# A hybrid encoder kernel: two opening tiles computed by feature halves, with six weight buffers

**Profiler page.** One profiled execution on the slowest core, in us unless ns is written; L12 is line 12 of the kernel. 1 busy time (PEld: TensorE's weight loads), 2 busy tenths in 40 slices (PEclk: granted clock), 3 DMA queues, 4 the chain that ended last, 5 costly groups with the idle time before them and its releaser, 6 DMA issues.

```text
span 1807.0 us, 32092 instructions
## 1 busy us (share of the span) xinstructions
PE 1774.4 (98%) x10220; PEld 1475.6 (82%) x10220; DVE 1127.4 (62%) x2493; ACT 554.9 (31%) x1968; POOL 114.2 (6%) x278
## 2 busy tenths in 40 slices
PE   5999999999999999999999999999999999999998
PEld 2788888888888888888878888888888888888886
DVE  3765566655665566656766656656656666566566
ACT  3321222212222222212344434434333334344342
POOL 1000000000000000000000000000000000000000
PEclk8999999999999999999999999999999999999999
DMA  9666555554555555555766565565565665655655
GB/s 373 205 174 173 162 131 150 130 147 130 142 149 126 140 128 152 134 131 133 226 179 178 161 186 162 152 194 146 159 190 146 172 173 149 186 161 152 194 138 152
DMA packets 488563, 296.67 MB, mean 164 GB/s; under 512 B 348650, under 2 KB 423610, under 8 KB 487492
## 3 DMA queue, kind: packets, MB, share of 16 engines
q1 hardware_dynamic: 488516, 296.08, 59.1%
HBM read 174.27 MB, written 121.71 MB: 164 GB/s over the span
## 4 chain that ended last, share of the span: by engine, by line
PE 92%; issue 2%; DMA 2%; DVE 2%; SPq 1%; ACT 1%; POOL 0%; DVEq 0%; POOLq 0%; ACTq 0%
PE bank L1418 80%; PE bank L1625 2%; PE bank L1595 2%; PE bank L1518 2%; PE bank L1516 2%; PE bank L1510 2%; PE bank L1504 2%; DVE wl L321 1%; SPq L526 1%; DMA aqk_scratch<-aqk_row 1%; DMA g_scratch<-a_gate 0%; DMA hf<-h_scratch 0%; DMA a_gate<-g_scratch 0%; SPq L438 0%; ACT p_in L824 0%
## 5 line engine op out<-in xcount | busy, mean ns | idle before, releaser
L1418 PE MATMUL bank<-wh,hh 128*128 128x512 f32 x1592 | 398.4, 392 | 5.7 <-DVE hh L1148 2.7
L1418 PE MATMUL bank<-wh,hl 128*128 128x512 f32 x1592 | 393.0, 389 | 0.0
L1418 PE MATMUL bank<-wl,hh 128*128 128x512 f32 x1592 | 392.2, 388 | 0.7 <-DVE wl L321 0.7
L1418 PEld LDWEIGHTS bank<-wh,hl 128*128 128x128 f32 x1592 | 298.5, 188 | 62.0 <-issue 0.4
L1418 PEld LDWEIGHTS bank<-wl,hh 128*128 128x128 f32 x1592 | 297.9, 188 | 62.6 <-DVE wl L321 1.1
L1418 PEld LDWEIGHTS bank<-wh,hh 128*128 128x128 f32 x1592 | 293.5, 188 | 66.7 <-issue 7.1
L748 ACT ACTIVATE hf<-xn,tiny_a 128x128 f32<-128x128 f32 (+1 forms) x248 | 98.6, 480 | 355.3 <-DVE xn L982 355.3
L1418 PE MATMUL bank<-wh,yh 128*128 128x512 f32 x528 | 131.5, 390 | 0.0
L1418 PE MATMUL bank<-wh,yl 128*128 128x512 f32 x528 | 131.3, 390 | 0.0
L1418 PE MATMUL bank<-wl,yh 128*128 128x512 f32 x528 | 131.1, 389 | 0.0
L1418 PEld LDWEIGHTS bank<-wh,yl 128*128 128x128 f32 x528 | 98.9, 188 | 21.2 <-issue 0.7
(11 more groups left out here) (167 smaller groups left out, 2330.0 us busy)
## 6 DMA issues: line engine op xcount, KB each, us to landing
xt<-in_x_prompt SPq DMA_DIRECT2D x64, 512.0 KB, 3.8
p_scratch<-p_in SPq DMA_DIRECT2D x264, 96.0 KB, 1.8
p_in<-p_scratch SPq DMA_DIRECT2D x66, 384.0 KB, 3.4
h_scratch<-hf SPq DMA_DIRECT2D x33, 512.0 KB, 2.9
hf<-h_scratch SPq DMA_DIRECT2D x33, 512.0 KB, 4.9
out<-xt SPq DMA_DIRECT2D x32, 512.0 KB, 4.4
xn_scratch<-xn SPq DMA_DIRECT2D x31, 512.0 KB, 2.9
xp<-xn_scratch SPq DMA_DIRECT2D x124, 128.0 KB, 2.9
```

The costliest lines, as they stand in the source:

```text
L1418: ins = mm(out, a[:, k, :], b[:, k, :], start=first and n == part[0] and k == chunks[0], stop=last and n == part[-1] and k == chunks[-1])
```

**Starting point.**

| what | value |
| --- | --- |
| time, median of 3 runs (lowest to highest) | 1809.46 us (1807.83 to 1811.37) |
| time of the profiled execution, and its span | 1808.83 us, 1807.0 us |
| TensorE (PE) busy | 1774.4 us, 98% of the span |
| VectorE (DVE) busy | 1127.4 us, 62% |
| ScalarE (ACT) busy | 554.9 us, 31% |
| PE busy in the first 10 us slices from 0 to 70 us | 1.57, 6.12, 5.18, 6.75, 9.35, 9.81, 8.88 us |

**Task.**

```python
mod = silu(c) @ w_ada + b_ada                      # (1, 3072)
shift, scale, gate = split(mod, 3)
h = rmsnorm(x, norm_g) * (1 + scale) + shift       # (rows, 1024)
rq, rk, rv, rg, aq, ak, av, ag = split(h @ w_in)   # w_in: (1024, 3328)
rq = rope(rq, pos);  rk = rope(rk, pos) * RET_DK ** -0.5
r_out, r_state = retention in chunks(rq, rk, rv)   # state carried from chunk to chunk
r_out = head_norm(r_out) * silu(rg)
a_out = sliding window attention with sinks(aq, ak, av) * silu(ag)
x = x + gate * (concat(r_out, a_out) @ w_out)
y = rmsnorm(x, final_g)
```

**Modification.** Features are taken in two halves (0 to 511 and 512 to 1023). The `w_ada` pieces now each hold one feature half of shift and scale, and the order of the loads is: `w_ada` for half 0, `w_in` rows of half 0 for groups 0 and 1, `w_ada` for half 1, `w_in` rows of half 0 for groups 2 and 3, `w_in` rows of half 1 for all groups. Eight row tiles of phase A now share their memory with two further weight buffers. Tiles 0 and 1 have PSUM banks of their own for their groups, so that partial sums of both tiles stay open; x of tile 1 is loaded into another buffer and need not wait for tile 0's. TensorE does groups 0 and 1 of both tiles over half 0, then groups 2 and 3 of tile 0 over half 0, then half 1 of tile 0's four groups and of tile 1's first two, the retention of tile 0, and tile 1's last two groups whole. VectorE rotates tile 1's queries and keys ahead of its other work of that slot, its keys are sent off for their turn through DRAM ahead of the other transfers of the slot, and h of tile 2 is turned and split earlier. The number of matmuls of the projection is unchanged.

```diff
+        stage45 = sb("stage45", [P, 2, 2048], F32, phase_a)
+        q_row, k_row, q_t, v_row = (stage45[:, 0, n * COLS:(n + 1) * COLS] for n in range(4))
+        v_dec, r_gate, r_out, state_s = (stage45[:, 1, n * COLS:(n + 1) * COLS] for n in range(4))
...
-        stages = [stage01[:, 0], stage01[:, 1], stage23[:, 0], stage23[:, 1]]
+        stages = [stage01[:, 0], stage01[:, 1], stage23[:, 0], stage23[:, 1], stage45[:, 0], stage45[:, 1]]
...
+        x_banks = (xb0, xb1), (qs_b, ky_b)
+        hf_first = [hf, xp[:, :].rearrange("p (k r) -> p k r", k=KC)]
...
-        pieces = [("ada", w_ada_k[:, k, 0:2 * D]) for k in range(KC)]
-        pieces += [("w", w_in_k[:, 4 * s:4 * s + 4, off:off + COLS], g, 4 * s)
-                   for g, off in enumerate((OFF_RQ, OFF_RK, OFF_RV, OFF_RG)) for s in range(2)]
+        w_ada_h = w_ada_k[:, :, 0:2 * D].rearrange("p k (m h c) -> p k m h c", m=2, h=2)
+        ada_halves = [[("ada", [w_ada_h[:, k, :, h, :] for k in (2 * s, 2 * s + 1)]) for s in range(4)] for h in range(2)]
+        w_halves = [[("w", w_in_k[:, 4 * h:4 * h + 4, off:off + COLS], g, 4 * h)
+                     for g, off in enumerate((OFF_RQ, OFF_RK, OFF_RV, OFF_RG))] for h in range(2)]
+        pieces = ada_halves[0] + w_halves[0][0:2] + ada_halves[1] + w_halves[0][2:4] + w_halves[1]
+        FIRST_ADA, FIRST_W = ((0, 1, 2, 3), (6, 7, 8, 9)), ((4, 5, 10, 11), (12, 13, 14, 15))
+        FIRST_GATE = len(pieces)
...
+        slot_of, turn_of, turns = [], [], [0] * 6
+        early_slots = (0, 1, 2, 3, 4, 5, 0, 1, 2, 3, 4, 5, 0, 1, 2, 3, 0, 1, 2, 3)
...
+        def z_bank(i, t, g):
+
+            if static(i) and t <= 1:
+                return ((za0, za1, xb0, qs_b), (ky_b, xb1, za0, za1))[t][g]
+            return (za0, za1)[g % 2]
+
+        def swap_of(i, t):
+
+            return (upd_b, xb0)[t] if static(i) and t <= 1 else xb1
...
-            for n in range(4, FIRST_W + 2):
-                load_piece(sp, n)
-            sp.wait_ge(xn_done, 1)
-            sp.dma_start(xt0[:, :], x_prompt[P:2 * P, :]).then_inc(x_loaded, 16)
-            for n in range(FIRST_W + 2, FIRST_W + 4):
+                for h in range(2):
+                    sp.dma_start(bias_rows[64 + 32 * j + 2:64 + 32 * j + 3, h * KV:(h + 1) * KV],
+                                 norm_g[:, h * COLS + j * KV:h * COLS + (j + 1) * KV]).then_inc(mod_loaded, 16)
+            load_piece(sp, 4)
+            sp.dma_start(xp[:, :], x_prompt[P:2 * P, :]).then_inc(x1_loaded, 16)
+            for n in range(5, 12):
                 load_piece(sp, n)
             sp.dma_start(rope[:, :], rope_tab[0]).then_inc(rope_loaded, 16)
             sp.dma_start(decay[:, :], decay_tab).then_inc(tab_loaded, 16)
             sp.dma_start(qdec[:, :], qdec_tab.partition_broadcast(P)).then_inc(tab_loaded, 16)
             sp.dma_start(vdec, vdec_tab).then_inc(tab_loaded, 16)
-            for n in range(FIRST_W + 4, FIRST_GATE):
+            for n in range(12, FIRST_GATE):
                 load_piece(sp, n)
+            sp.wait_ge(xn_done, 1)
+            sp.dma_start(xt0[:, :], x_prompt[2 * P:3 * P, :]).then_inc(x_loaded, 16)
...
+                if static(i) and t == 1:
+                    key_trip(i, t)
+                    next_rope(t)
...
+                    src = xp[:, :] if static(i) and t == 0 else hf[:, :, :].rearrange("p k r -> p (k r)")
+                    sp.dma_start(h_dram[t + 1], src).then_inc(h_stored, 16)
+                    if static(i) and t == 0:
+                        next_rope(t)
+                        sp.wait_ge(xn_done, 3)
+                        sp.dma_start(xn_dram[2], xn[:, :]).then_inc(xn_stored, 16)
+                        sp.wait_ge(xn_stored, 16)
+                        sp.wait_ge(h_stored, 16 * 2)
+                        sp.wait_ge(lo_done, 2)
+                        load_blocks(xp, xn_dram[2], xp_loaded)
+                    if not static(i) or t >= 2:
...
+            def evacuate(t):
+
+                act.wait_ge(x_transposed, t + 1)
+                for half in range(2):
+                    last = nc.scalar.activation(hf_first[t][:, 4 * half:4 * half + 4, :].rearrange("p k r -> p (k r)"),
+                                                x_banks[t][half][:, :], ACT.Copy)
+                last.then_inc(x_evacuated, 1)
+
+            def modulate_second(half):
+
+                act.wait_ge(mod_ready, half + 1)
+                act.wait_ge(x_evacuated, 2)
+                for k in range(4 * half, 4 * half + 4):
+                    last = nc.scalar.activation(hf_first[1][:, k, :], hf_first[1][:, k, :], ACT.Identity,
+                                                bias=h_shift[:, k, 0:1], scale=h_scale[:, k, 0:1])
+                if half == 0:
+                    last.then_inc(h1_front, 1)
                 else:
-                    wait(act, x_turned, t - 1)
+                    last.then_inc(h_done, 2)
...
             square(0, 0)
-            split_hi(act, FIRST_W)
-            act.wait_ge(mod_ready, 1)
-            modulate(0, 0, chunks=range(KC // 2, KC))
-            split_hi(act, FIRST_W + 1)
+            evacuate(0)
+            split_hi(act, FIRST_W[0][0])
             square(0, 1)
-            for n in range(FIRST_W + 2, FIRST_W + 4):
+            split_hi(act, FIRST_W[0][1])
+            evacuate(1)
+            modulate_second(0)
+            for n in FIRST_W[0][2:4] + FIRST_W[1][0:2]:
                 split_hi(act, n)
+            modulate_second(1)
+            for n in FIRST_W[1][2:4]:
+                split_hi(act, n)
+            square(1, 0)
...
                     wait(dve, s_ready, t - 1)
                     V.transpose(k_t[:, :], k_in).then_inc(kt_done, 1)
-                if more and not (static(i) and t == 0):
+                early = static(i) and t == 1
...
+                if more and not early:
                     normalise(*nxt)
+                if early:
+                    rotate_queries(i, t)
                 if back:
                     wait(dve, s_ready, t)
                     wait(dve, out_ready, t - 1)
                     V.tensor_tensor(s_t[:, :], qs_b[:, :], decay[:, :], ALU.mult).then_inc(st_done, 1)
-                if front:
-                    wait(dve, za_ready, 4 * t + 1)
-                    wait(dve, rope_loaded, 16 * (t + 1))
-                    wait(dve, q_turned, t)
-                    wait(dve, k_done, t)
-                    rotate(t, za0, q_row, zq_read, q_mul, q_done)
+                if early:
+                    rotate_keys(i, t)
...
+            def modulate_first(h):
+
+                dve.wait_ge(mod_ready, h + 1)
+                dve.wait_ge(x_evacuated, 1)
+                for k in range(4 * h, 4 * h + 4):
+                    last = V.tensor_scalar(hf[:, k, :], hf[:, k, :], h_scale[:, k, 0:1], h_shift[:, k, 0:1], ALU.mult, ALU.add)
+                last.then_inc(h_front, 1)
+                dve.wait_ge(h_front, h + 1)
+
+            def split_half(t, h):
+
+                ks = slice(4 * h, 4 * h + 4)
+                hi_sem, lo_sem = ((hi_front, lo_front), (hi_done, lo_done))[h]
+                V.tensor_copy(hhs[t][:, ks, :], hf_first[t][:, ks, :]).then_inc(hi_sem, 1)
+                dve.wait_ge(hi_sem, t + 1)
+                V.tensor_tensor(hls[t][:, ks, :], hf_first[t][:, ks, :], hhs[t][:, ks, :].bitcast(F32),
+                                ALU.subtract).then_inc(lo_sem, 1)
...
-            for n in range(FIRST_W, FIRST_W + 2):
+            modulation(0)
+            modulate_first(0)
+            split_half(0, 0)
+            split_lo(dve, FIRST_W[0][0])
+            normalise(0, 1)
+            split_lo(dve, FIRST_W[0][1])
+            dve.wait_ge(h1_front, 1)
+            split_half(1, 0)
+            modulation(1)
+            for n in FIRST_W[0][2:4]:
                 split_lo(dve, n)
-            normalise(0, 1)
-            for n in range(FIRST_W + 2, FIRST_W + 4):
+            modulate_first(1)
+            split_half(0, 1)
+            for n in FIRST_W[1][0:3]:
                 split_lo(dve, n)
+            rotate_queries(0, 0)
+            split_lo(dve, FIRST_W[1][3])
+            dve.wait_ge(h_done, 2)
+            split_half(1, 1)
+            rotate_keys(0, 0)
+            normalise(1, 0)
+            dve.wait_ge(tab_loaded, 48)
+            decay_values(0, 0)
+            gate_values(0, 0)
+            dve.wait_ge(q_turned, 1)
+            V.tensor_tensor(q_t[:, :], turned_banks(0)[0][:, :], qdec[:, :], ALU.mult).then_inc(qt_done, 1)
+            dve.wait_ge(state_loaded, 16)
+            for h in range(RH):
+                V.tensor_scalar(state_s[:, h * DK:(h + 1) * DK], state_s[:, h * DK:(h + 1) * DK],
+                                GAMMA[h] ** -HALF, None, ALU.mult)
...
+            def ada(h, s):
+
+                n = FIRST_ADA[h][s]
+                arrived(pe, n)
+                for kk in range(2):
+                    k = 2 * s + kk
+                    for j in range(4):
```

(142 more changed lines are left out.)

257 lines of the change are left out of this document (98 added, 159 removed).

**Predicted.** TensorE, 98% busy, sets the time; only the opening, limited by loads, has idle time. 6.7 us less work behind the last split, minus 1.3 us new waits, gains 5.4 us: 1804.0 us, 1800.5 to 1808.5 in 8 cases of 10.

**Effect.** New time over old: 1.0018, so close to no change.

The changed kernel takes 1812.03 us (median of 16 runs, 1809.59 to 1815.61), the kernel before 1808.33 us beside it (16 runs, 1807.22 to 1812.34). The ratio is 1.0018 with a 95% interval of 1.001 to 1.0026: slower by about 0.2%, where I had forecast 1804.0 us. The profiled execution took 1813.52 us with a span of 1811.7 us, so it lies 1.5 us above its median; the profiled execution of before lay 0.5 us above its own.

A forecast was written before the change was run, and what follows sets the result against it.

The forecast's parts named there:

- 5.4 us less: Whole kernel: gain left after 6.7 us less TensorE work behind the last low split and 1.3 us off for new waits.
- the work that moves: Opening: half 0 of tile 1's groups 0 and 1, 24 matmuls at 0.227 us each, done while the loads run.
- 27.9 us of TensorE work: Behind the last low split: 100 matmuls 22.7 us, two row transposes 1.7 us, tile 0's retention about 3.5 us; before, 34.6.
- the two transposes of rows: TensorE work remaining behind the last low split, put at 1.7 us.
- the last split at the same time: Opening: same 16 MB through full DMA engines, so last weights and their low split near 57.6 us (53.09 + 4.49).
- 1.3 us for all new waits: Opening: taken off the gain for tile 0's rotation between its last splits and its retention waiting for queries, both on VectorE.
- the way to the other side: Opening: early matmuls at clock 0.71, or weight pieces 10 to 15 asked late, last weights 10 us later; kernel 1814 us.
- the rotation ahead of the last split: VectorE, opening: rotation between tile 0's last splits delays them; part of the 1.3 us for new waits.
- the retention of tile 0: Opening: now waits for its queries on VectorE, part of the 1.3 us; its own TensorE work about 3.5 us.
- 6.7 us less work behind the split: TensorE work from the last low split to the end of tile 2's first group: 27.9 us instead of 34.6.

**Why the prediction was wrong.**

**The main cause of the loss.** I forecast 1804.0 us, 5.4 us less than the 1809.46 us measured until then; the changed kernel takes 1812.03 us against 1808.33 us before. It is the order of the transfers behind the opening. Tile 1's rotated queries go through DRAM, and the change lets three loads be issued ahead of their store: 1 MB of gate weights, four bias rows and 0.5 MB of x. The store took 6.42 us, VectorE, which works in order, stood 1.87 us, the values behind it came late, and TensorE waited 2.54 us. With only these loads moved behind the round trips the store took 3.02 us, TensorE's wait was 0.58 us, and the kernel took 1808.65 us, the time of before (ratio 1.0000, 0.999 to 1.001). On the order in which one queue works the Trainium skill, in its page "DMA: Bandwidth & Descriptors", section "Queues, rings and completion order", says that each DMA engine takes the descriptors of a queue in ring order. The store of 0.25 MB behind 1.5 MB of loads agrees with it, 6.42 us against 3.02. Where the late store costs the time differs: in a second profile of the changed kernel tile 1's retention began at 91.47 us, before the 92.23 of the kernel before, and the loss fell in tile 2's slot.

**Right: the work that moves.** I said that 24 matmuls of tile 1 would be done while the loads run, and that 27.9 us of TensorE work would remain after the last low split. From the end of that split (60.58 us) to the retention of tile 1 (93.37 us) it took 32.8 us, and the difference of 4.9 us is idle and slow time: 0.78 us before the retention of tile 0 for ScalarE's copy of the keys, 2.54 us for the values, and about 1.6 us in 8 matmuls at the lower clock (3.65 us where a second execution took 2.08). The count of matmuls and their price held; the two transposes of rows, put at 1.7 us, took 0.60 us each.

**Wrong: the last split at the same time.** The prediction put the last weights and their low split at 57.6 us because the bytes are the same. The split ended at 60.58 us, 3.0 us later, for two reasons. The weights came later: the last high split, which waits for them in both kernels, started at 54.89 us instead of 52.01 (first row before, second after).

```profile
52.01 1.92 ACT L317 ACTIVATE wh<-stage 128x2048 fp32r<-128x2048 f32 x1 [1.25 <-DMA stage<-in_w_in]
...
54.89 1.92 ACT L323 ACTIVATE wh<-stage 128x2048 fp32r<-128x2048 f32 x1 [0.83 <-DMA stage<-in_w_in]
```

And VectorE rotated tile 0's queries first: the high part was done at 56.81 us, the low split started at 58.30. These 1.5 us the prediction had named, but inside its 1.3 us for all new waits. With the three loads moved, and this rotation moved behind the split, the split ended at 58.25 us, 0.7 us later than before (in an execution whose last high split also ended 1.0 us sooner than the changed kernel's).

The weights were not asked for late, which I had named as the way to the other side: SyncE was done with issuing them at 41.56 us, before at 44.58 us. The DMA engines were as full as before (share 1.05 from 30 to 50 us) but moved less: the windows from 0 to 50 us add up to 18.7 MB before (272, 426, 401, 386 and 381 GB/s for 10 us each) and to 17.8 MB after (232, 392, 389, 386, 383). In all seven profiles with the new order they add up to 17.8 to 18.0 MB, and to 18.3 MB with the old order in the new memory. The missing 0.84 MB lies in the first 30 us, where the modulation weights now come in runs of 2 KB instead of 8 KB, the first of them with eight issues in place of four, and their bias rows with twelve small ones in place of six. At 385 GB/s it is 2.2 us. Equal volume was not equal time here. That the runs of 2 KB are the reason, and not the issues, no run tells apart.

**Wrong: 1.3 us for all new waits.** Behind the split alone they came to 4.9 us, and most of it, the 2.54 us for the values and the 1.6 us of slow matmuls after them, in a place that I had not named. I had named the rotation ahead of the last split (1.5 us, part of the 3.0 above) and the retention of tile 0 (0.78 us). With the rotation moved behind the split, on top of the three loads, TensorE's wait for the split went, the retention of tile 0 began at 67.20 instead of 69.76 us, and the kernel took 1810.55 us, no less than without this step (1808.65 us). The sum for the changed kernel: 6.7 us less work behind the split, 3.0 us later split, 4.9 us of waits and clock, together 1.2 us later; measured, 93.37 against 92.23 us.

**What I left out: the early start has to pass the slots behind it.** TensorE arriving sooner is worth something only if the round trips of the next tiles are sooner too. With the three loads moved, tile 1's retention began 1.6 us early and the lead was lost in tile 2's slot, where x of tile 3 came back 5.40 us after VectorE was free. With the gate pieces put into later slots the lead was 2.8 us at the retention of tile 2 (114.80 against 117.58 us) and was lost in tile 5's slot, behind two pieces at once. With the three loads moved and the gate loads nearly left out it was 2.8 us and stayed, and the kernel came out just below the kernel before (ratio 0.9988, 0.9978 to 0.9999). From the retention of tile 1 to phase B that run took 788.94 us and the kernel before 789.12 us, so it is not that less traffic made the loop faster; the kernel before was not run without these loads. So the bulk loads ahead of the round trips are what keeps this lead away. Even then it is 2.8 us at the retention of tile 2, about half of the 5.4 us forecast, and that run closes the sum: its new waits behind the split were 0.78 and 0.58 us, 1.4 us in all and near the 1.3 us allowed, but its split ended at 60.14 us, 2.6 us later than before, and 6.7 - 2.6 - 1.4 is 2.7 us, where 2.8 us were measured.

**What stays open.** The three profiles of the changed kernel have the retention of tile 2 at 118.7 to 119.5 us, 1.2 to 2.0 us later than the 117.58 us of before, while the medians differ by 3.7 and 3.1 us. The rest, some 1 to 2.5 us, is not seen in the profiled openings. The change of phase near 900 us took 119.4 us before and 120.2 to 122.3 us after, but 121.8 us with the old order in the new memory, whose median time is that of before. One piece of this is no part of the change: a wait of 1.0 to 1.5 us near 906 us, which is there with the old order and missing in two of the three profiles of the changed kernel. For the rest, with one or three profiles of a kernel, I can't tell scatter from cause. That moving the three loads gives back all of the median loss says that it hangs on them, by whatever way.

**What to carry to other kernels.**

When work is pulled forward, follow each transfer that the new schedule issues in the same queue: a small round trip that an in-order engine waits for should not stand behind megabytes that nobody needs yet. Price a load by what the windows moved, not by its volume alone, since shorter runs and more issues together moved 0.84 MB less in 50 us, with the DMA engines as busy. And before counting a gain at the opening, look for the next tile's wait that ends last; a lead that meets it unchanged is given back there.

**What the runs showed that I had not expected.**

A wait of 2.5 us on TensorE sometimes cost 4 us. After 2.54 and 3.07 us of idle the clock was low and the next 8 matmuls took 3.65 and 3.50 us (granted clock 0.83 and 0.84 in that window), but after 2.76 us, in the same place of the same kernel, they took 2.08 us at a clock of 1.00. In another run two groups of 8 matmuls took 3.12 and 2.61 us after 1.98 us of idle (0.87 in that window), and 8 took 2.08 us after 2.47 us. The levels are 1.2 and 2.4 GHz; which wait falls to the lower one differs from execution to execution.

The change between the two phases, where several small round trips meet the loads of new weights, took between 119.35 and 122.31 us in nine profiled executions of kernels that do the same work there, and between 120.24 and 122.31 us in three of the one changed kernel. The three longest have a wait of 1.0 to 1.5 us near 906 us that the others lack, for nothing that the profile shows. That spread of 3 us is as large as the effect under study, so that a single profile can't carry a sum over the whole span.
